# A two-layer hybrid decoder step: norm sums kept as rows, spread by rank-one products, and a reworked first norm

## The edit

**Sums as rows.** For the output norms of both plans and for the queries' squares, four matmuls with 32 columns of ones as weights and 512 columns of squares as moving data put head i's sums, as a row of 512, on the 32 partitions from 32 i on, all in one bank. Root and inverse are then taken of a tile of 128 x 512. **Spreads.** A head's inverse goes to all partitions by one matmul with 32 rows: the weights are a column that is one on the first of each 32 partitions (`rowm`) and zero elsewhere. In the delta plan all four stand behind z block 32, in banks 4 to 7. The queries' norm and the output's are taken under one root: `qe` = (sum of q squares + L2_EPS) * EPS * P * P, then the output's sums are added. **Order.** Inverse before the state decay; masked product `vb` at the end of `vector_samples`; `am` cleared behind the norm; in the merge's block (0, 2) the samples' squares ahead of a weight split. **The first norm.** x arrives in four transfers, the squares go straight to eight buffers, vectors and logits come through ScalarE's queue, the lower bounds are moved behind the norm, VectorE takes the low half of tile 0, the splits of tiles 2 and 3 and the transfer of the other constants go behind ScalarE's rounding of a half, and both inverses come ahead of the first scaled block.

```diff
 # delta plan, TensorE
                 for i in range(4):
+                    if g == 0:
+                        pe.matmul(bank(6)[32 * i:32 * i + 32, 0:T], ones[:, 0:32], sq4[0][:, i, 0:T], start=True, stop=True)
+                        continue
                     for t in range(QT):
-                        at = 8 * t + 4 * g + i
-                        pe.matmul(bank(7)[:, at:at + 1], sq4[g][:, i, P * t:P * t + P], ones[:, 0:1], start=True, stop=True)
+                        at = 4 * t + i
+                        pe.matmul(bank(7)[:, at:at + 1], sq4[1][:, i, P * t:P * t + P], ones[:, 0:1], start=True, stop=True)
...
-                elif i >= 2:
-                    w(V_, f"on{i - 2}")
-                for t in range(QT):
-                    mm = pe.matmul(bank(4 + i % 2)[:, P * t:P * t + P], v48[:, 4 * i + t:4 * i + t + 1].to_broadcast([P, P]),
-                                   ident, start=True, stop=True)
-                mm.then_inc(*T_.step(f"ob{i}"))
+                r = slice(32 * i, 32 * i + 32)
+                pe.matmul(bank(4 + i)[:, 0:T], m["rowm"][r, 0:1].to_broadcast([32, P]), qe[r, :],
+                          start=True, stop=True).then_inc(*T_.step(f"ob{i}"))
             def outer(s):
-                w(V_, "sa0" if s else "vb")
+                w(V_, "sa0" if s else "on3")
...
                 w(S_, "oq")
                 for i in range(4):
-                    for t in range(QT):
-                        mm = pe.matmul(bank(5)[:, 4 * i + t:4 * i + t + 1], sqo[:, i, P * t:P * t + P], ones[:, 0:1],
-                                       start=True, stop=True)
+                    mm = pe.matmul(bank(5)[32 * i:32 * i + 32, 0:T], ones[:, 0:32], sqo[:, i, :], start=True, stop=True)
...
-            elif 32 <= zi < 34:
-                spread_block(2 * (zi - 32))
-                spread_block(2 * (zi - 32) + 1)
+            elif zi == 32:
+                for i in range(4):
+                    spread_block(i)
 # delta plan, ScalarE, behind z block 30
-                w(V_, "ov")
-                e.activation(v48, v48, ACT.Sqrt, bias=m["eps"][:, :], scale=1.0 / P).then_inc(*S_.step("ostd"))
-            elif zi == 31:
                 w(T_, "kvt")
                 e.activation(kT, bank(6)[:, 128:256], ACT.Copy).then_inc(*S_.step("kt"))
+                w(V_, "ov")
+                e.activation(v32, bank(7)[:, 96:128], ACT.Sqrt, bias=m["eps"][:, :], scale=1.0 / P)
+                e.activation(qe, qe, ACT.Sqrt, scale=1.0 / P).then_inc(*S_.step("ostd"))
 # delta plan, VectorE: vector, vector_samples, vector_norm
+            w(T_, "ls0")
+            e.tensor_scalar(qe, bank(6), L2_EPS, EPS * P * P, ALU.add, ALU.mult).then_inc(*V_.step("qe"))
...
-            e.tensor_tensor(ss, ss, egs.unsqueeze(2).to_broadcast([P, 32, P]), ALU.mult)
             w(T_, "oss")
-            e.tensor_tensor(v48[:, 0:16], bank(5)[:, 0:16], cq2, ALU.mult)
-            e.tensor_copy(v48[:, 16:48], bank(5)[:, 16:48]).then_inc(*V_.step("ov"))
+            e.tensor_tensor(qe, bank(5), qe, ALU.add).then_inc(*V_.step("ov"))
+            w(S_, "kt")
+            e.tensor_tensor(vb, bank(6)[:, 256:384].unsqueeze(1).to_broadcast([P, B, P]),
+                            m["mask8"].unsqueeze(2).to_broadcast([P, B, P]), ALU.mult).then_inc(*V_.step("vb"))
...
             w(S_, "ostd")
-            e.reciprocal(v48, v48)
+            e.reciprocal(qe, qe).then_inc(*V_.step("or"))
+            e.reciprocal(v32, v32)
...
+            e.tensor_tensor(ss, ss, egs.unsqueeze(2).to_broadcast([P, 32, P]), ALU.mult)
             for i in range(4):
                 w(T_, f"ob{i}")
 # HGRN plan: TensorE's sums and spreads change as above (bank 7; banks 6 and 7 in turn)
 # HGRN plan, ScalarE at b == 3, VectorE at b == 3
-                w(V_, "ov")
-                e.activation(v48, v48, ACT.Sqrt, bias=m["eps"][:, :], scale=1.0 / P).then_inc(*S_.step("ostd"))
+                w(T_, "oss")
+                e.activation(nr, bank(7), ACT.Sqrt, bias=m["eps"][:, :], scale=1.0 / P)
+                e.activation(v32, bank(6)[:, 64:96], ACT.Sqrt, bias=m["eps"][:, :], scale=1.0 / P).then_inc(*S_.step("ostd"))
...
-                e.reciprocal(v48, v48)
+                e.reciprocal(nr, nr)
+                e.reciprocal(v32, v32)
                 e.drain().then_inc(*V_.step("or"))
...
+            D.vector_norm(e, l)
             e.memset(am, 0.0)
-            D.vector_norm(e, l)
-            D.vector_values(e, l)
 # the start: SP, ScalarE, VectorE
-            sp.dma_start(x, ins["x"]).then_inc(x_loaded, 16)
+            sp.dma_start(const[:, 0:2 * P], ins["const"][:, 0:2 * P]).then_inc(ident_in, 16)
+            for i in range(4):
+                sp.dma_start(x[:, 2 * i:2 * i + 2, :], ins["x"][:, 2 * i:2 * i + 2, :]).then_inc(x_loaded[i], 16)
...
+            for k in range(KD):
+                if k % 2 == 0:
+                    act_e.wait_ge(x_loaded[k // 2], 16)
+                act_e.activation(sq_in[:, k, :], x[:, k, :], ACT.Square).then_inc(sq_done, 2)
+            act_e.activation(rstd[:, NBLK - 1:NBLK], eps[:, :], ACT.Sqrt)
             for s in range(2):
                 split_hi(act_e, s - 4, s)
...
-            for a in range(2):
-                h_highs(0, a, range(KD))
+            h_highs(0, 0, range(KD))
+            late_splits()
+            h_highs(0, 1, range(KD))
+            late_constants()
+            act_e.wait_ge(lbx, 1)
+            act_e.activation(lbw[:, 4:12], lbw[:, 4:12], ACT.Exp).then_inc(lbx, 1)
...
+            for k in range(1, KD):
+                dve.wait_ge(sq_done, 2 * k + 2)
+                dve.tensor_tensor(sq_sum, sq_in[:, 0, :] if k == 1 else sq_sum, sq_in[:, k, :], ALU.add)
+                d = dve.drain()
+            d.then_inc(sum_done, 16)
...
                 inverses(i, 0)
+                if i == 0:
+                    inverses(i, 1)
...
+            dve.wait_ge(loaded, 32)
             next_gains(0)
+            bounds_below()
+            split_lo(dve, 0, 0)
             norm(0)
+            bounds()
```

More of the change, by code:

```diff
@@ L1225, in during_next @@
                 w(S_, "oqs")
-                pe.matmul(bank(5)[:, 16:48], ones, rs64[:, 0:32], start=True, stop=True).then_inc(*T_.step("oss"))
+                pe.matmul(bank(7)[:, 96:128], ones, rs64[:, 0:32], start=True, stop=True).then_inc(*T_.step("oss"))
                 w(V_, "kvp")
@@ L1597, in vector_norm @@
                 op = o_d[:, i, 0:T]
[L1598 removed]
+                e.scalar_tensor_tensor(op, op, scalar_of("dng"), bank(4 + i), ALU.mult, ALU.mult)
                 e.drain()
@@ L1612, in vector_states @@
                 a.then_inc(*V_.step(f"sa{s}"))
-        def vector_values(self, e, l):
-            e.wait_ge(T_.sem, T_.at("kvt", l))
-            e.wait_ge(S_.sem, S_.at("kt", l))
-            e.tensor_tensor(vb, bank(6)[:, 256:384].unsqueeze(1).to_broadcast([P, B, P]),
-                            m["mask8"].unsqueeze(2).to_broadcast([P, B, P]), ALU.mult).then_inc(*V_.step("vb"))
     p = Plan()
@@ L1667, in hgrn_plan @@
                [f"u{i}.{t}" for i in range(1, 9) for t in range(QT)] + [f"st{t}" for t in range(QT)] + ["smp"]
-               + ["so", "ov", "or", "vb", "on0", "on1", "on2", "on3"] + [f"sa{i}" for i in range(4)])
+               + ["so", "or", "vb", "on0", "on1", "on2", "on3"] + [f"sa{i}" for i in range(4)])
     states_in, saved = sem("hgrn_states_loaded"), sem("hgrn_outputs_saved")
@@ L1776, in spread_block @@
                 w(V_, "vb" if i < 2 else f"on{i - 2}")
-                for t in range(QT):
-                    mm = pe.matmul(bank(6 + i % 2)[:, P * t:P * t + P], v48[:, 4 * i + t:4 * i + t + 1].to_broadcast([P, P]),
-                                   ident, start=True, stop=True)
-                mm.then_inc(*T_.step(f"ob{i}"))
+                r = slice(32 * i, 32 * i + 32)
+                pe.matmul(bank(6 + i % 2)[:, 0:T], m["rowm"][r, 0:1].to_broadcast([32, P]), nr[r, :],
+                          start=True, stop=True).then_inc(*T_.step(f"ob{i}"))
             def outer(i):
@@ L1802, in during_merge @@
                 for i in range(4):
-                    for t in range(QT):
-                        mm = pe.matmul(bank(7)[:, 4 * i + t:4 * i + t + 1], sqo[:, i, P * t:P * t + P], ones[:, 0:1],
-                                       start=True, stop=True)
+                    mm = pe.matmul(bank(7)[32 * i:32 * i + 32, 0:T], ones[:, 0:32], sqo[:, i, :], start=True, stop=True)
                 mm.then_inc(*T_.step("osp"))
@@ L1808, in during_merge @@
                 w(S_, "oqs")
-                pe.matmul(bank(7)[:, 16:48], ones, sqs, start=True, stop=True).then_inc(*T_.step("oss"))
+                pe.matmul(bank(6)[:, 64:96], ones, sqs, start=True, stop=True).then_inc(*T_.step("oss"))
             elif i == 0 and b >= 4:
@@ L2000, in vector_merge @@
                                 m["mask8"].unsqueeze(2).to_broadcast([P, B, P]), ALU.mult).then_inc(*V_.step("vb"))
-            elif i == 0:
```

(34 more changed lines are left out.)

94 lines of the change are left out of this document (34 added, 60 removed), and 4 rows, old and new, of the table V_.

## The program it belongs to

```python
x = x + 1/2 * SwiGLU_1(RMSNorm(x))
h = RMSNorm(x); z = h @ w_in
# A: sparse attention   B: gated DeltaNet (4 heads of 128)   C: HGRN2 (4 heads of 128)
x = x + merged @ w_out
x = x + 1/2 * SwiGLU_2(RMSNorm(x))
```

```python
def rms_norm(x, g):
    y = xf * lax.rsqrt(jnp.mean(xf * xf, axis=-1, keepdims=True) + NORM_EPS)
def l2_normalize(x):
    return xf * lax.rsqrt(jnp.sum(xf * xf, axis=-1, keepdims=True) + L2_EPS)
```

## Baseline

| | |
|---|---|
| runs | 3220.77, 3222.84, 3225.12 us; median 3222.84 |
| profiled execution | 3220.29 us, of which the span from first to last instruction 3218.5 |
| TensorE busy | 3027.7 us (94%) |
| mean granted TensorE clock | 0.959 |
| VectorE, ScalarE, GpSimd busy | 1114.6, 1109.5, 1136.4 us (35%, 34%, 35%) |
| moved by DMA | 283 MB, mean 88 GB/s |

### Its profile

The page is one execution under the profiler, slowest core; times in us unless marked ns, Lnnn a source line. Parts: engine busy times, 40 slices in busy tenths (PEclk is TensorE's granted clock), DMA queues, the critical chain, the costliest instruction groups (busy, mean ns, idle before and its releaser), DMA issues.

```text
span 3218.5 us, 68911 instructions
## 1 busy us (share of the span) xinstructions
PE 3027.7 (94%) x28968; PEld 2585.0 (80%) x28968; DVE 1114.6 (35%) x2253; ACT 1109.5 (34%) x1949; POOL 1136.4 (35%) x664
## 2 busy tenths in 40 slices
PE   6999999997899999999999999898889999999998
PEld 5888877567778887888888888775678788888887
DVE  4222333634163336222242224247242633352210
ACT  3333233451223333333243323334412332343322
POOL 2434431423122443344434444224231223433444
PEclk9999998998899999999999999989898999999999
DMA  4343240100121232232333333210001222322233
GB/s 148 116 140 99 92 148 29 53 21 8 53 92 73 97 124 78 100 104 94 100 116 120 134 96 133 85 49 34 27 2 66 93 84 93 122 85 98 99 97 119
DMA packets 83565, 283.37 MB, mean 88 GB/s; under 512 B 13330, under 2 KB 22418, under 8 KB 80786
## 3 DMA queue, kind: packets, MB, share of 16 engines
q1 hardware_dynamic: 82050, 273.49, 25.1%
q10 hardware_dynamic: 1296, 6.65, 0.5%
HBM read 265.01 MB, written 15.09 MB: 87 GB/s over the span
## 4 chain that ended last, share of the span: by engine, by line
issue 56%; POOL 21%; PE 17%; DVE 3%; ACT 1%; POOLq 1%; DMA 0%; DVEq 0%; ACTq 0%; SPq 0%
POOL w_lo L2173 21%; PE pair L2224 5%; PE pair L408 1%; PE pair L298 1%; PE pair L445 1%; PE pair L419 1%; PE pair L2197 1%; PE pair L394 1%; PE pair L1061 1%; PE pair L970 1%; DVE arena L1391 1%; PE pair L354 1%; PE pair L1063 1%; PE pair L1051 0%; DVE arena L1489 0%
## 5 line engine op out<-in xcount | busy, mean ns | idle before, releaser
L2173 POOL TENSOR_TENSOR w_lo<-raw,w_hi 128x1024 f16<-128x1024 f32 x452 | 1000.0, 2223 | 1803.4 <-ACT w_hi L2169 1803.4
L2197 PE MATMUL pair<-h_hi,w_hi 128*128 128x260 f16 x4192 | 1160.5, 277 | 3.3 <-ACT mixed L483 1.9
L2197 PE MATMUL pair<-h_lo,w_hi 128*128 128x260 f16 x4192 | 1159.8, 277 | 0.0
L2197 PE MATMUL pair<-h_hi,w_lo 128*128 128x260 f16 x4192 | 1159.7, 277 | 0.0
L2197 PE MATMUL pair<-arena,w_hi 128*128 128x260 f16 x4096 | 688.6, 275 | 8.4 <-DVE arena L2786 8.4
L2169 ACT ACTIVATE w_hi<-raw 128x1024 f16<-128x1024 f32 x452 | 463.8, 1051 | 343.4 <-PE pair L2197 208.3
L2197 PE MATMUL pair<-arena,w_lo 128*128 128x260 f16 x2048 | 563.1, 275 | 0.0
L2197 PEld LDWEIGHTS pair<-h_hi,w_hi 128*128 128x128 f16 x4192 | 415.8, 99 | 74.8 <-issue 15.3
L2197 PEld LDWEIGHTS pair<-h_hi,w_lo 128*128 128x128 f16 x4192 | 413.7, 99 | 59.2
L2197 PEld LDWEIGHTS pair<-h_lo,w_hi 128*128 128x128 f16 x4192 | 413.9, 99 | 58.2
L2197 PEld LDWEIGHTS pair<-arena,w_hi 128*128 128x128 f16 x4096 | 401.7, 98 | 64.1 <-DVE arena L2786 9.5
(11 more groups left out here) (431 smaller groups left out, 3276.9 us busy)
## 6 DMA issues: line engine op xcount, KB each, us to landing
raw<-in_w_up SPq DMA_DIRECT2D x180, 512.0 KB, 3.5
raw<-in_w_z SPq DMA_DIRECT2D x84, 512.0 KB, 3.5
raw<-in_w_dn SPq DMA_DIRECT2D x64, 512.0 KB, 3.5
raw<-in_w_mg SPq DMA_DIRECT2D x48, 512.0 KB, 3.5
raw<-in_w_dn SPq DMA_DIRECT2D x32, 384.0 KB, 3.1
raw<-in_w_wb SPq DMA_DIRECT2D x24, 512.0 KB, 3.5
raw<-in_w_out SPq DMA_DIRECT2D x16, 512.0 KB, 3.5
arena<-in_slc_pages SPq DMA_DIRECT2D x32, 128.0 KB, 3.1
```

What stands on the lines that cost most here:

```text
L2173: e.tensor_tensor(w_lo[s % 4], raw[s % 2], w_hi[s % 4], ALU.subtract).then_inc(w_split, 1)
L2197: mm = pe.matmul(out, w[s % 4][:, kw, :], xx(kx), start=(first and i == 0 and p == 0), stop=(last and i == len(ks) - 1 and p == 2))
```

## Forecast, written ahead of the run

TensorE, busy for 94% of the span, was taken as the bound. Start -13.8 us and both layers' terms -21.2 summed to -35.0, from 3220.3 to 3185.3; with 2.5 for the median, 3187 us, range 3172 to 3208.

## Measured

The kernel now needs 0.81% less time.

The changed kernel took 3196.27 us (median of 4 runs, 3191.97 to 3202.0) against 3222.26 us for the kernel before (4 runs): a ratio of 0.9919, 95% interval [0.9902, 0.9937]. So it is faster, 26 us, as forecast by sign and inside the range of 3172 to 3208, but 9 us slower than the 3187 that I gave. Its profiled execution took 3196.5 us, span 3194.7, mean granted clock 0.959 (before: 3220.29, 3218.5, 0.959). A second, later comparison gave 3198.0 us (6 runs, 3187.24 to 3204.69) against 3229.07 (11 runs, 3222.89 to 3234.84): 0.9901 [0.9883, 0.9919].

What follows compares the result with a forecast made beforehand.

Steps and rivals of the forecast that it cites:

- The start: First norm: squares need only x and both spreads come before the first product, at 18.9 instead of 36.64 us; gain 13.8 us.
- The fourth rival: First norm: VectorE's blocks and late tiles hold the first loop, half of 13.8 lost, 3194 us; chance 0.12.
- The sums as rows: Norm sums: four matmuls take 1.15 us without the clock's fall; -4.0 us per layer for delta and for HGRN output sums.
- The first rival: Sums as rows: column strips run one after the other, 4.3 instead of 1.15 us a bundle, 3206 us; chance 0.1.
- The query sums: First delta sums and the next block, which ran mostly at half clock: together -7.3 us per layer.
- The spreads: Inverses' spread to all partitions: delta's two bursts become one, -2.4 us; HGRN's four become lone matmuls, +0.8 us; per layer.
- The waits: TensorE stalls per layer: +4.0 us for the late delta inverse, +1.4 us for HGRN's masked product behind its inverse.
- A wait that long may bring the clock down; half a chance of 1.7: +0.9: Delta spread: TensorE's stall for the inverse may lower the clock, costing 1.7 us at half a chance; +0.9 us per layer.
- the second rival: Clock falls all the same behind the new sums and behind the stalls, +12 us, 3199 us; chance 0.17.
- The third rival: Both normed tails: VectorE becomes the bound and the kernel gets slower, 3234 us; chance 0.04.

Runs made afterwards that it cites:

- experiment 1: Kernel before with only the first norm's rework, mixers as before: 3217.11 us, ratio 0.9962.
- experiment 8: experiment 4 with the state decay moved back ahead of the wait for the sums of squares: 3179.53 us, ratio 0.985.
- experiment 4: Changed kernel with the delta inverse right behind the masked product and the HGRN roots ahead of ScalarE's weight splits: 3188.14 us, ratio 0.9886.
- experiments 2: Changed kernel with the first norm as in the kernel before, so the mixers' edits alone: 3209.18 us, ratio 0.9947.
- experiment 3: Changed kernel with the HGRN norm's part as in the kernel before: 3197.89 us, ratio 0.9905.
- experiment 7: Changed kernel with the delta mixer's norm as in the kernel before: 3216.06 us, ratio 0.9957.
- experiment 9: No edits: the kernel before profiled a third time, 3229.52 us, and the changed kernel without the first norm's rework profiled again, 3207.26 us.

## Afterwards

### Why the prediction came out as it did

The direction, the mechanisms and most sizes were right; the forecast was 9 us too low. (The sum gives 3187.8; I wrote 3187.)

- **The start.** Right by its steps in the first profile: sums at 13.5 for 13.2 us, first scaled block 17.5 for 17.4, first product 19.0 for 18.9, gain 13.3 for 13.8. VectorE's additions set the pace, as said: seven from 7.93 us, 0.77 a step where I took 0.82. But the chain now begins with the landing of x's first quarter, and that was at 5.44 us only in this profile; in the eight profiles with the new start it was at 5.44 to 7.55, and the next tile's first product at 36.2 to 38.5. Over three profiles of each kernel the start gives 12.0 us. The fourth rival (a start that gives half) is out, by the profile and by experiment 1.
- **The sums as rows.** 1.06 to 1.07 us for four matmuls where I took 1.15 from the strips of L1200 and L1710; the clock behind them at 1.00. The first rival (one strip after the other, 4.3) is out. TensorEngine Tiling (Array Packing), in the section "Key Properties", a page of the Trainium skill, says that tiles of the array work independently; the trace agrees for four strips of 32 columns, with 1.06 us for the four. The query sums gave 7.5 a layer for 7.3.
- **The spreads.** The bundles came out nearly right: -2.4 in the delta plan (experiment 8), +1.1 a layer for +0.8 in HGRN (60.72 against 59.66 with the wait gone, experiment 4). The waits, too: 3.3 for 4.0 and 1.2 for 1.4. **The step that failed is "A wait that long may bring the clock down; half a chance of 1.7: +0.9".** Of the 12 delta spreads in profiles with that wait (the kernel after, experiments 2 and 3) the stretch was 34.3 to 34.5 us in 11 and 31.7 in one. So the chance was nearer one than a half, and the price 2.7 instead of 1.7, since the bundle itself ran at the low level, too. In HGRN a wait of 1.24 us was enough (0.72 in the window around it): 63.7 us in 10 of 12 stretches, 62.0 in two, so 1.7 us a layer for which I had put down nothing. The falls cost 8.8 us in both layers where I had 1.8; the shorter waits took 1.7 of that back. Experiments 4 and 8 show it by its absence. This is the second rival in part: its mechanism at the waits, not behind the sums, where it put the fall too.
- **What I had not looked at.** The clock also changed where nothing was touched. In the samples' products with the states (L1187 to L1226) the low clock took 6.8 instead of 13.7 us, 3.3 us a layer gained. It goes with the delta part of the change: 15.7 us in all 16 stretches of kernels that have it, 18.9 in nine and 17.3 in one of the ten of kernels that don't, experiment 7 among them. Which of its edits does it, and why, no run shows. It cancels the miss at the spreads, and that is luck: the forecast had neither. Of the attention's +12.7 us in the pair of profiles some 6 are the luck of the first profile, since the kernel before itself has it at 49 or at 55 us. The other 6.9, the difference of the means, or 3.4 us a layer, may belong to the change (experiment 9), by a cause that no run shows. I summed against one profiled execution and took its untouched stretches as constants, while the attention alone varies by 6 to 8 us a layer.
- **The third rival** (VectorE the bound of both tails, slower) did not come: no L1602 or L1613 kept TensorE waiting in the change.
- **Still open.** By the runs the change gives 26 us (interval 20 to 32) and 32 us (26 to 38) in the two comparisons. The terms of the change in the first pair of profiles, without the attention, give 29.5 + 6.6 = 36.1; in the mean of three profiles of each kernel they give 33.3, the attention takes 6.9 back, and the spans differ by 26.7 us. So what is left open is the attention: whether its 6.9 us are a cost of the change or a worse lot, the data can't tell, though experiment 9 leans to a cost of some size. Nor is it shown what decides where in the attention the clock falls. The Trainium skill says (TensorE: Matmul & The Clock Gate, section "Part 1: The HAM clock gate") that the stretches by which the chip judges TensorE's activity run freely and don't start with the kernel; no run here could test that, though it would fit the same code drawing 49.0 or 55.3.

### What to carry to other kernels

A reduction over partitions with few results is cheaper as 32 columns of weights in four strips with wide moving data than as many one-column matmuls, above all where the clock falls behind the latter. What it adds is a wide inverse, and a wait for it can take everything back, as in the HGRN plan here (experiment 3): put it directly behind its root, and put nothing between it and its readers that could lie in an idle time further ahead (both together gave some 0.5% more here). When a forecast is a difference to one profiled execution, profile the kernel before two or three times first, to learn which untouched stretches are constants. And where a chain is made to begin with a transfer, its landing time is part of the forecast: here it moved by 2.1 us from one execution to another.

### What the runs showed of the hardware that I had not expected

- One and the same program took 49.0 or 55.3 us for 366 records of attention (L354's have 8 moving columns) with TensorE busy throughout, at a mean granted clock of 0.79 or 0.69; over all profiles the stretch took 49.0 to 58.6 us.
- A wait of 1.24 us ahead of a lone matmul of 32 rows was enough for the 1.2 GHz level to follow at the HGRN spread, in 10 of 12 stretches (63.7 us against 62.0 in the two where it did not follow); without the wait the stretch took 60.7 us. The wait of 1.09 us ahead of L971 was followed by a clock of 1.00.
- Four 32-column strips with 512 f32 columns each take 1.06 us together, and four 32-row strips 1.14 (L1202), so rows and columns of the array can be shared out at nearly the same price.
- VectorE's f32 inverse takes 3.34 us for 512 elements a row, and an addition of the same width with one operand in PSUM 0.69 (L1577, L1578 in experiment 8): the inverse costs nearly five times as much.
